# Meta scores as two half-array matmuls, and another order of sums, banks, folds, casts and row loads

## What was changed

- `me`: each of the two matmuls (heads of p = 0 and p = 1) takes 64 columns of the meta keys and writes its own 64 partitions, with a tile position; before, both took 128 columns and were accumulated.
- VectorE's halves (`block_sums`) and meta rows (`meta_sums`) move from directly behind the tables' product to the next `pv` (or the `qk` of step 1).
- The folds of tile 0 are spread one by one in a step; the banks of the round robin start at another number and are reset at `yp` too; two `up` groups of the MLP are computed before the last eight `ot`.
- In the first list `zp` 0 and 1 of tile 0 come before k and v of tile 1, and the pooled outputs are put off by 10 keys, not 5, in the first list and the mixing groups.
- The first normalisation of the MLP moves: squares to `ot` of tile 0 and behind `de` 7 of mixing group 1, rows to its `ya`, from mixing group 2.
- The gain and the identity are loaded by ScalarE's queue, the first rows before them in SyncE's; the pooled tile 1 is loaded before the second gain; row loads follow each row's own store.
- The casts of the MLP weights: `up0` becomes the last of them (mixing group 6, from tile 0); the others have other places.

```diff
--- before.py
+++ after.py
@@ -24,6 +24,7 @@
...
 POOL_LAG = 5
+EARLY_UP = 2
 KB = 1024
@@ -48,7 +49,7 @@
...
     out += [("k", 0, 0), ("k", 0, 1), ("v", 0, 0), ("v", 0, 1)] + [("tr", -1, 1)] + [("tr", 1, b) for b in range(TB)]
-    out += [("k", 1, 0), ("k", 1, 1), ("v", 1, 0), ("v", 1, 1), ("kh", 0), ("kh", 1), ("vh", 0), ("zp", 0, 0), ("zp", 0, 1), ("zh", 0)]
+    out += [("zp", 0, 0), ("zp", 0, 1), ("zh", 0), ("k", 1, 0), ("k", 1, 1), ("v", 1, 0), ("v", 1, 1), ("kh", 0), ("kh", 1), ("vh", 0)]
     out += [("q", t, c) for t in range(2) for c in range(4)] + [("zp", 0, 4), ("zp", 0, 5), ("zh", 2)]
@@ -95,15 +96,13 @@
...
             out.append(("me", t, s // 2))
-        out += fill[i:i + first[s]]
+        fold = folds[3 * s - 6:3 * s - 3] if s > 1 else []
+        out += fold[0:1] + fill[i:i + first[s]] + fold[1:2]
         i += first[s]
...
             out += [("pv", t, s - 1), ("de", t, s - 1)]
-        out += fill[i:i + second[s]]
+        out += fill[i:i + second[s]] + fold[2:3]
         i += second[s]
-        if s > 1:
-            out += folds[0:3]
-            folds = folds[3:]
     out += [("pv", t, 7), ("de", t, 7)]
@@ -117,7 +116,7 @@
...
         lists.append(one)
-    lists[-1] += [("ot", nt - 1, b, hf) for b in range(TB) for hf in range(2)]
+    lists[-1] += [("up", 0, c) for c in range(EARLY_UP)] + [("ot", nt - 1, b, hf) for b in range(TB) for hf in range(2)]
     return lists
@@ -132,7 +131,7 @@
...
     bank_of, before, last = {}, {}, {}
-    rr = 0
+    rr = -sum(len(keys) for keys in order[:nt - 1]) % 8
 
@@ -157,15 +156,15 @@
...
             else:
-                if key[0] == "ya" and key[2] == 0:
+                if key[-1] == 0 and (key[0] == "yp" or key[0] == "ya" and key[1]):
                     rr = 0
...
                 inside = False
-    rr = 0
+    rr = EARLY_UP
     for t in range(nt):
-        for c in range(32):
+        for c in range(EARLY_UP if t == 0 else 0, 32):
             group(("up", t, c), [rr % 8])
@@ -436,11 +435,7 @@
...
 
-            sp.dma_start(out=identf[:], in_=ident_d).then_inc(sems["ident"], 16)
-            x_rows(0, 0)
-            sp.dma_start(out=g1[:], in_=gmix_d.partition_broadcast(128)[:, 0, :]).then_inc(sems["g1"], 16)
-            for b in range(1, TB):
-                x_rows(0, b)
+            norm_rows(0)
             for b in range(2):
@@ -498,8 +493,8 @@
...
                 x_rows(0, b)
+            load_pooled(1)
             sp.dma_start(out=g2[:], in_=gmlp_d.partition_broadcast(128)[:, 0, :]).then_inc(sems["g2"], 16)
-            load_pooled(1)
             load_ga(1)
@@ -519,11 +514,10 @@
...
                     load_gp(t + 1)
-                if t == 1:
-                    for b in range(TB):
+                for b in range(TB):
+                    if t == 1:
                         sp.wait_ge(sems["u2_row"], b + 1)
                         sp.dma_start(out=u2_s[b], in_=ub2[:, b % 2, :]).then_inc(u2_out[b % 2], 16)
-                for b in range(TB):
                     sp.wait_ge(h2_out[b], 16 * t)
@@ -652,6 +646,13 @@
...
                              lambda kc: wot[:, kc, hf * 512:(hf + 1) * 512])
+                elif stage == "up":
+                    if t == 0 and c % 8 == 0:
+                        pe.wait_ge(mlp_in[f"up{c // 8}"], 32 if c == 16 else 16)
+                    if c == 0:
+                        for b in range(TB):
+                            pe.wait_ge(turned2[b], 16 * (t + 1))
+                    mm = run(key, 8, lambda kc: wup[:, c // 8, kc, (c % 8) * 128:(c % 8 + 1) * 128], lambda kc: u2T[:, kc, :])
                 mm.then_inc(sems["mm"], 1)
@@ -679,8 +680,9 @@
...
                 for p in range(2):
-                    mm = pe.matmul(bank(key), lhsT=KTm[:, p, :], rhs=qT[t % 2][:, 4 * p:4 * p + 4, b * 128:(b + 1) * 128],
-                                   start=(p == 0), stop=(p == 1))
+                    mm = pe.matmul(bank(key)[64 * p:64 * p + 64, :], lhsT=KTm[:, p, 64 * p:64 * p + 64],
+                                   rhs=qT[t % 2][:, 4 * p:4 * p + 4, b * 128:(b + 1) * 128],
+                                   start=True, stop=True, tile_position=(0, 64 * p))
                 mm.then_inc(sems["mm"], 1)
@@ -728,16 +730,8 @@
...
             for t in range(nt):
-                for c in range(32):
-                    key = ("up", t, c)
-                    if t == 0 and c % 8 == 0:
-                        pe.wait_ge(mlp_in[f"up{c // 8}"], 32 if c == 16 else 16)
-                    if c == 0:
-                        for b in range(TB):
-                            pe.wait_ge(turned2[b], 16 * (t + 1))
-                    free(key)
-                    mm = run(key, 8, lambda kc: wup[:, c // 8, kc, (c % 8) * 128:(c % 8 + 1) * 128], lambda kc: u2T[:, kc, :])
-                    mm.then_inc(sems["mm"], 1)
+                for c in range(EARLY_UP if t == 0 else 0, 32):
+                    dense(("up", t, c))
                 for pos, b, hf in down_order(t, nt):
@@ -833,6 +827,8 @@
...
 
+            act.dma_start(out=g1[:], in_=gmix_d.partition_broadcast(128)[:, 0, :]).then_inc(sems["g1"], 16)
+            act.dma_start(out=identf[:], in_=ident_d).then_inc(sems["ident"], 16)
             for b in range(TB):
@@ -885,8 +881,11 @@
...
                             act.activation(out=dst, in_=tstg[:, j, :], func=AF.Exp).then_inc(sems["tables"], 1)
-                    if stage_ == "ya" and t == 1 and key[2] % 2 == 1:
-                        squares2(0, key[2] // 2)
+                    if stage_ == "ot" and key[1] == 0 and key[3] == 1 and key[2] < 2:
+                        squares2(0, key[2])
+                    if key == ("de", 1, 7):
+                        squares2(0, 2)
+                        squares2(0, 3)
             for t in range(nt):
@@ -940,6 +939,17 @@
...
                                          op0=ALU.mult, op1=ALU.mult).then_inc(sems["u2_row"], 1)
+
+            def block_sums(n):
+
+                if n >= 2:
+                    tp, s2 = divmod(n - 2, 8)
+                    dve.wait_ge(*ev("mm", "de", tp, s2))
+                dve.wait_ge(sems["masked"], 2 * n + 2)
+                for r in range(2):
+                    pt = PT[:, tabs_of(n) + r, :]
+                    dve.tensor_tensor(out=PTs[:, tabs_of(n) + r, :], in0=pt[:, 0:512], in1=pt[:, 512:1024],
+                                      op=ALU.add).then_inc(sems["presum"], 1)
 
@@ -1041,7 +1051,7 @@
...
                 rows(-1, b)
-            late, step = [], 0
+            late, step, unsummed = [], 0, []
             for i, keys in enumerate(order):
@@ -1050,8 +1060,13 @@
...
                             rows(3, b)
+                    if stage_ == "pv" or stage_ == "qk" and key[2] == 1:
+                        for n in unsummed:
+                            block_sums(n)
+                            meta_sums(n)
+                        unsummed = []
                     step += 1
-                    if late and (step - late[0][1] >= POOL_LAG or len(late) > 2):
+                    if late and (step - late[0][1] >= (POOL_LAG if -mixing < t < 0 else 2 * POOL_LAG) or len(late) > 2):
                         pool_out(late.pop(0)[0])
@@ -1074,23 +1089,13 @@
...
                                 dve.tensor_tensor(out=pt, in0=pt, in1=tab[:, kvh, :], op=ALU.mult).then_inc(sems["masked"], 1)
-                        for r in range(2):
-                            pt = PT[:, tabs_of(n) + r, :]
-                            dve.wait_ge(sems["masked"], 2 * n + r + 1)
-                            if r == 0 and n >= 2:
-                                tp, s2 = divmod(n - 2, 8)
-                                dve.wait_ge(*ev("mm", "de", tp, s2))
-                            dve.tensor_tensor(out=PTs[:, tabs_of(n) + r, :], in0=pt[:, 0:512], in1=pt[:, 512:1024],
-                                              op=ALU.add).then_inc(sems["presum"], 1)
-                        if s % 2:
-                            meta_sums(n)
+                        unsummed = [n]
                     elif stage_ == "me":
...
                                           op=ALU.mult).then_inc(sems["mmasked"], 1)
-                        meta_sums(8 * t + 2 * key[2])
                     elif stage_ == "de":
@@ -1130,10 +1135,10 @@
...
                                               scalar2=1.0 / (2 << (j // 2)), op0=ALU.mult, op1=ALU.mult).then_inc(sems["pws"], 1)
-                    if key == ("ya", 1, 7):
+                    if key == ("ya", 1, 0):
                         variances2(0)
-                    if stage_ == "qk" and t == 2 and key[2] < TB:
-                        rows2(0, key[2])
+                    if stage_ == "ya" and t == 1 and key[2] in (2, 3, 5, 7):
+                        rows2(0, (2, 3, 5, 7).index(key[2]))
             dve.wait_ge(sems["gfin"], 16)
@@ -1247,15 +1252,12 @@
...
                 cast_half(f"ot{h}", wot[:, :, h * 512:(h + 1) * 512], sems["wot"])
-            pool.wait_ge(*ev("mm", "q", nt - 1, 7))
```

(14 more changed lines are left out.)

## The computation

```python
def sliding_window_attention(q, k, v, sinks, rel_bias):
    ...
    # per block of 128 queries: 16 meta keys, the 128 keys before, the 128 keys of the block
    s = jnp.einsum("bnqhgd,bnkhd->bnhgqk", qb, kb).astype(jnp.float32) * scale + bias[None]
    s = jnp.where(valid[None, :, None, None], s, -jnp.inf)
    ...
    p = jnp.exp(s - m)
    probs = p / (jnp.sum(p, axis=-1, keepdims=True) + jnp.exp(sink - m))
    o = jnp.einsum("bnhgqk,bnkhd->bnqhgd", probs.astype(vb.dtype), vb)
    ...

def hybrid_layer(h, rel_bias, norm_mix_g, w_in, pool_w, pool_scale, w_pool_br, sinks,
                 w_attn_br, w_out, norm_mlp_g, w_up, w_down):
    B, L, _ = h.shape
    u = rms_norm(h, norm_mix_g)
    z = u @ w_in
    ...
    z_pool, z_q, z_k, z_v, z_gp, z_ga = jnp.split(z, [o1, o2, o3, o4, o5], axis=-1)

    pooled = multiscale_pool(z_pool)
    mixed = jnp.einsum("blgc,gcd->blgd", pooled, pool_w).reshape(B, L, POOL_WIDTH)
    y_pool = (mixed * pool_scale) @ w_pool_br
    ...
    y_attn = sliding_window_attention(q, k, v, sinks, rel_bias) @ w_attn_br

    merged = jax.nn.sigmoid(z_gp) * y_pool + jax.nn.sigmoid(z_ga) * y_attn
    h = h + merged @ w_out

    u2 = rms_norm(h, norm_mlp_g)
    h = h + jnp.square(jax.nn.relu(u2 @ w_up)) @ w_down
    return h

```

## Where the time went without the edit

| | before |
|---|---|
| three timed runs, us | 1992.2, 2050.6, 2212.3 (median 2050.6) |
| profiled execution, us | 1989.8 |
| its span, slowest core (all cores), us | 1988.2 (1975.3 to 1988.2) |
| TensorE matmul busy | 1870.1 us (94%) |
| VectorE, ScalarE, GpSimd busy | 650.9 (33%), 660.2 (33%), 533.7 (27%) us |
| mean granted TensorE clock | 0.987 to 0.989 |
| chain that ended last | TensorE 82%, DMA 7%, issue 4%, VectorE 4% |

### One profiled run, no edit

One profiled execution on the slowest core, in us unless ns is written; L12 is line 12 of the kernel. 1 busy time (PEld: TensorE's weight loads), 2 busy tenths in 40 slices (PEclk: granted clock), 3 DMA queues, 4 the chain that ended last, 5 costly groups with the idle time before them and its releaser, 6 DMA issues.

```text
span 1988.2 us, 27109 instructions; the slowest of 8 cores (1975.3 to 1988.2 us)
## 1 busy us (share of the span) xinstructions
PE 1870.1 (94%) x8864; PEld 832.2 (42%) x9040; DVE 650.9 (33%) x1066; ACT 660.2 (33%) x1043; POOL 533.7 (27%) x615
## 2 busy tenths in 40 slices
PE   4999999999798978999999999999999999999998
PEld 2444444444333323333334444444444444444443
DVE  2122211220455776778874012121211011121202
ACT  4243443344452443444541303122131404132220
POOL 3344334433320000000000514334250605233240
PEclk9999999999999999999999999999999999999999
DMA  9935324343459677775377422222212122322201
GB/s 211 172 117 160 103 110 127 117 149 121 103 112 254 139 186 170 201 182 162 126 178 240 152 64 85 64 85 64 82 41 48 64 64 85 64 85 64 85 1 43
DMA packets 115927, 232.53 MB, mean 117 GB/s; under 512 B 64528, under 2 KB 76944, under 8 KB 108944
## 3 DMA queue, kind: packets, MB, share of 16 engines
q1 hardware_dynamic: 100896, 187.79, 29.2%
q0 software_dynamic: 14896, 42.99, 13.5%
HBM read 180.43 MB, written 78.64 MB: 130 GB/s over the span
## 4 chain that ended last, share of the span: by engine, by line
PE 82%; DMA 7%; issue 4%; DVE 4%; ACT 1%; POOL 1%; SPq 0%; DVEq 0%; another core or an unknown queue 0%; POOLq 0%; ACTq 0%
PE ps L580 57%; PE ps L750 22%; DMA xs<-x_own 3%; DMA gp<-s_gp 1%; DMA pooled<-s_pooled 1%; PE ps L699 1%; PE ps L671 1%; DMA s_u<-ub 1%; DVE PTs L1083 1%; DMA s_h<-xs 1%; PE ps L682 1%; DVE PTs L953 1%; DVE gp L1011 1%; PE ps L712 1%; PE ps L695 1%
## 5 line engine op out<-in xcount | busy, mean ns | idle before, releaser
L580 PE MATMUL ps<-u2T,wup 128*128 128x512 bf16 x2008 | 443.2, 380 | 6.4 <-DVE xs L1028 4.3
L750 PE MATMUL ps<-wdn,arena 128*128 128x512 bf16 x2006 | 441.0, 379 | 2.2
L1280 POOL TENSOR_TENSOR arena<-relu 128x512 bf16<-128x512 f32 x256 | 281.4, 1102 | 153.9 <-ACT relu L795 153.4
L580 PEld LDWEIGHTS ps<-u2T,wup 128*128 128x128 bf16 x2048 | 200.7, 98 | 247.7 <-issue 7.6
L750 PEld LDWEIGHTS ps<-wdn,arena 128*128 128x128 bf16 x2048 | 200.4, 98 | 241.6
L795 ACT ACTIVATE relu<-ps 128x512 f32<-128x512 f32 x256 | 152.7, 596 | 289.6 <-PE ps L580 286.9
L849 ACT ACTIVATE PT<-ps 128x1024 bf16<-128x1024 f32 x128 | 123.8, 1019 | 178.1 <-PE ps L671 178.1
L795 ACT ACTIVATE stage<-ps 128x512 bf16<-128x512 f32 x192 | 114.5, 597 | 191.8 <-PE ps L580 189.3
L906 ACT ACTIVATE junk<-xs 128x1024 bf16<-128x1024 f32 x32 | 33.8, 1057 | 416.6 <-DVE xs L1148 416.6
L1148 DVE TENSOR_TENSOR xs<-xs,ps 128x512 f32<-128x512 f32 x64 | 43.7, 686 | 386.7 <-PE ps L750 386.4
L580 PE MATMUL ps<-pooled,wpb 128*128 128x512 bf16 x494 | 122.8, 391 | 28.6 <-DVE gp L1011 20.1
(11 more groups left out here) (104 smaller groups left out, 1567.6 us busy)
## 6 DMA issues: line engine op xcount, KB each, us to landing
xs<-x_own SPq DMA_DIRECT2D x64, 512.0 KB, 9.3
xs<-s_h SPq DMA_DIRECT2D x60, 512.0 KB, 5.4
s_h<-xs SPq DMA_DIRECT2D x32, 512.0 KB, 4.6
out<-xs SPq DMA_DIRECT2D x32, 512.0 KB, 2.8
s_q<-stage SPq DMA_DIRECT2D x16, 512.0 KB, 2.6
s_pooled<-pooled_st SPq DMA_DIRECT2D x8, 1024.0 KB, 5.0
s_ga<-stage SPq DMA_DIRECT2D x16, 512.0 KB, 3.1
s_gp<-stage SPq DMA_DIRECT2D x16, 512.0 KB, 2.8
```

Source lines behind the costliest of these rows:

```text
L580: mm = pe.matmul(o, lhsT=lhs(kc), rhs=rhs(kc), start=(kc == 0), stop=(kc == nk - 1))
L750: mm = pe.matmul(bank(("dn", t, b, hf)), lhsT=arena[:, j * 8 + kc, b * 128:(b + 1) * 128], rhs=wdn[:, j, kc, hf * 512:(hf + 1) * 512], sta ...
L1280: pool.tensor_tensor(out=arena[:, c, :], in0=relu[:, n % 2, :], in1=relu[:, n % 2, :], op=ALU.mult).then_inc(sems["relued"], 1)
```

## Measured

The kernel now needs 1.4% less time.

The changed kernel takes 0.9863 of the time of the kernel before, with a 95% interval of 0.9836 to 0.9889: about 27 us less. Its median of four runs is 1966.4 us, its profiled execution 1967.9 us, against 1989.8 us for the profiled execution before. In some executions, whatever the kernel, the cores of one die are granted a lower clock and take longer (2202.7 us after; the 2050.6 and 2212.3 us before are as far off), so gains are counted here from the ratio, which leaves these out, and from the two traces. The forecast of 1957 us was counted from the profiled 1989.8 us; from there the kernel gained 21.9 us. The slowest core's span fell by 21.8 us, the mean of the eight cores by 27.6.

The account below looks back on a forecast made before the run. TensorE was taken to bound the kernel, busy 1870.1 of 1988.2 us. Terms 5.5 + 1.5 + 6.5 + 20 + 2 - 3, about 33 us, led from the profiled 1989.8 to 1957 us, range 1935 to 2000.

Parts of the forecast that it names:

- the opening: Opening stretch: pooled outputs put off by 10 keys save 5.5 us; rows loaded ahead of the gain, perhaps 1.5.
- the meta scores: Meta score pairs, on half the columns each: a pair gets about 0.2 us shorter, 6.5 us in all.
- the mixing groups: TensorE's waits in the mixing groups: moving MLP rows and weight casts and putting off sums returns 20 of 47 us.
- the end: End of the kernel: two up groups cover about 2 us.
- the price of the new order: Four rows within one branch group, beside its own copies, two of them waiting for a store: costs 3 us.
- The strongest way to a slower kernel: Start of the MLP: later, closer casts bring up0 or up2 late, holding TensorE 50 us, other gains lost: 2040 us.

## Afterwards

### Why the prediction missed where it did

The direction and the bound (TensorE's idle time) were right, and the total was near by luck: 33 us forecast, 21.9 measured between the two profiled executions, 27 by the ratio and 27.6 on the mean span of eight cores. Only the opening was priced within 2 us; the meta scores, the mixing groups and the end were off by some 5 us each, and the price of the new order by 13, a factor of five; these errors cancelled in part. The sizes below are means of the eight cores of a profiled execution.

**The largest part of the gain, and its main cause, is the new place of VectorE's sums.** With the sums put back behind the tables' product and all else changed, the kernel took 1989.3 us against 1967.9, its cores on the mean 25.2 us longer, as against a gain of 27.6 for the whole change (a part of the 25.2 may be the experiment's own, as its tiles of 61.7 us are longer than the 60.8 of the kernel before). Moved alone in the kernel before, the sums cut an undisturbed tile from 60.8 to 59.2 us, brought the last mixing group forward by 10.9 us and shortened the mean span by 8.7. So the sums are worth 9 to 11 us by themselves and up to 25 beside the other parts. The opening (9.0 us) and the end (7.4 us) do not hang on them: with the sums put back both gains stayed, and the mixing groups became 13.8 us longer than before the change. The mechanism: fillers write two banks in turn, VectorE works strictly in its list's order, and 1.77 us of sums stood ahead of the copy that frees a bank which TensorE needs within the same step.

**The mixing groups: 20 of 47 us of waits forecast, about 25 measured.** The prediction lumped the sums with the moved casts and rows. What is left of the 27.6 us for this term, with the other terms at their measured sizes, is about 25. The long waits did fall where it said: with the row store on time the stretches `ya` 1 to 2 and 2 to 3 went from 73.5 and 66.4 us to 60.6 and 60.7. With the sums alone moved they stayed at 73.4 and 66.3, so this part belongs to other edits, which were not tried one by one. It did not look at the short waits, some 0.5 us each for a bank, four or five in every tile. And two of the waits in its 47 us hardly moved or grew: 7.1 us for the pooled tile before and 6.9 after, 6.9 and 8.8 for the attention outputs, on the slowest core.

**The opening: 7 us forecast, 9.0 measured.** The step was right. The wait of 5.88 us for k of tile 1 went, and the first transpose came 1.9 us earlier on the slowest core.

**The meta scores: 6.5 us forecast, at most some 1.5 measured.** This term was read from busy time: 603 ns for a pair on the whole array, 386 ns for a pair on half. Busy time runs to the end of a matmul that the next one overlaps. From start to next start the pairs take 0.45 and 0.34 us, and where a pair follows a wait, nothing of that gain is left 2.4 us later. With the meta scores whole again the kernel took 1967.2 us against 1967.9, its mean span was 1.5 us longer, and a tile took 59.2 us against 59.1.

**The failed step: four rows of the MLP in one `ya` group, 3 us forecast, about 16 measured.** The prediction saw that two rows wait for a store, and took the store to be quick, though the longest wait of its own list (8.3 us for a gate product) was of this kind: in the kernel before, VectorE stood still for 7.97 us for a row's store and TensorE for 8.3 us behind it. The changed kernel had moved a cast of 2 MB (bf16) within HBM to 3.4 us ahead of that store, which landed after 21.9 us; VectorE stood still for 17.0 us, and TensorE for 17.0 us behind it. With only this cast issued earlier, at the value step that it had before the change, the store landed in 2.6 us, the stretch fell from 76.3 to 60.6 us, and the kernel took 1949.6 us. The four rows themselves cost little: 60.6 us is 1.5 more than an undisturbed tile. The prediction counted moving the casts as a pure gain; it never set the new time of each cast beside the new time of each small transfer that VectorE waits for.

**The same mechanism keeps the slowest core slow.** It was there before: beside a cast a gate load landed after 24.0 us, and VectorE waited 6.3 us for it. The change put the cast of `dn2` (a quarter of the down weights) 9 us ahead of the gate load of mixing group 5. On the slowest core that load landed after 22.3 us and TensorE waited 6.5 us; behind that wait its granted clock was 0.50, and the stretch came out 8.3 us longer. With the casts at the start of the groups the four tiles after the second took 59.0 to 59.1 us each on all cores, but two casts then met the last gate load, and that tile took 67.1 us, so that the kernel stayed at 1949.5. Why the same cast delays one core of two neighbours more than the other stays open.

**The end: 2 us forecast, 7.4 measured.** Only the bank waits ahead of the MLP behind the two up groups were counted. In the kernel before, VectorE waited 5.7 to 7.6 us for each pair of the last residual adds on the slowest core, while MLP weights were loaded, and TensorE 4.9 us for these adds on the mean; GpSimd now holds those loads back until the rows are there. Without that hold TensorE's waits were 2.2 us and the stretch 2.7 us longer on four cores, so it is a part. Another 1.5 us is a wait ahead of the last output projections that the two up groups now cover (1.5 us on every core before, none after). The remainder was not divided further.

The strongest way to a slower kernel, MLP weights that arrive after their first matmul, did not occur: on the slowest core no matmul of the MLP waited in the changed kernel.

### What to carry to other kernels

On an engine that works in a fixed order, put the copies that free a contended bank ahead of work that is needed only a step later: 1.8 us of sums, moved by a few instructions, gave 9 to 11 us alone and took back 25 when undone. Before moving a large cast or copy, list the small transfers that an engine will wait for while it is under way (the casts here took 16 to 25 us); one cast in the wrong place cost 16 us. Price a change of a matmul's form from the starts of successive matmuls, not from their busy time, and count the records of a group (x8, x7) first, as a missing one looks like a wait. Look at the slowest core beside the mean: here the mixing groups gave 11.2 us on the mean and 1.9 on the core that sets the time.

### What the runs showed of the hardware

A store of 256 KB lands after 2.6 us with only hardware-queue traffic around it (8.62 MB in 35 us, 76.9% of the engines' time), and after 21.9 us beside a casting copy of the software queue, though that stretch moved less (3.68 MB in 25 us, 98.8% of the engines' time). The bytes moved are no measure of the delay. The copy's packets hold an engine for 3.8 us each with 26 KB; whether their length or the full use of the engines makes the delay was not separated.

The same copy, issued 9.2 us ahead of the same load, took 23.0 us on core 0 and 17.5 us on core 2 in one execution, and in three traces it delayed always one of two neighbouring cores.

Behind a wait of 6.5 us TensorE's granted clock was 0.50, and eight matmuls took 3.59 us, not 1.90.

Two matmuls on half the columns each, between matmuls on the whole array, take 0.34 us from start to next start, against 0.45 us for two on the whole array.
